# Level products and masked copies of a chunked linear recurrence, cut to the blocks that the masks can keep

### What is the reference?

```python
def _hgrn2(q, k, v, logf, s0):          # chunks of 64 tokens
    tril = jnp.tril(jnp.ones((c, c), dtype=bool))
    def step(S, inp):
        qc, kc, vc, gc = inp
        b = jnp.cumsum(gc, axis=2)
        diff = b[:, :, :, None, :] - b[:, :, None, :, :]
        decay = jnp.exp(jnp.where(tril[:, :, None], diff, -jnp.inf))
        A = jnp.einsum('bhtk,bhsk,bhtsk->bhts', qc, kc, decay)
        o = jnp.einsum('bhts,bhsv->bhtv', A, vc) + jnp.einsum('bhtk,bhkv->bhtv', qc * jnp.exp(b), S)
        bl = b[:, :, -1:, :]
        S = jnp.exp(bl[:, :, 0, :, None]) * S + jnp.einsum('bhsk,bhsv->bhkv', kc * jnp.exp(bl - b), vc)
        return S, o
```

### What does the change do?

The product of a level is computed only on blocks in which its mask has entries: the two 64x64 diagonal halves for levels 0 to 4, two 32x32 blocks for level 5, one 64x64 block for level 6. The masked copies cover the two diagonal halves for levels 0 to 5 and the one block for level 6; the copy of the diagonal (s = t) stays whole.

```diff
--- before.py
+++ after.py
@@ -996,6 +996,14 @@
                     pe.wait_ge(mx_a.sem, mx_a(l, f"m {n}"))
 
                 Zq = Z[:, Z_HQ:Z_HQ + 4, :]
+                def level_blocks(i):
+
+                    if i < 5:
+                        return [(h, h) for h in halves]
+                    if i == 5:
+                        return [(slice(r, r + 32), slice(r + 32, r + 64)) for r in (0, 64)]
+                    return [(halves[0], halves[1])]
+
                 pe.wait_ge(hg_v.sem, hg_v(l, "f"))
                 for t in range(2):
                     for h in range(4):
@@ -1016,8 +1024,10 @@
                             pe.wait_ge(hg_v.sem, hg_v(l, f"a {i - 2}" if i >= 2 else "a diag"))
                         for t in range(2):
                             for h in range(4):
-                                x = m[:, h, t * 128:t * 128 + 128]
-                                last = mm(ps[:, b + t, h * 128:h * 128 + 128], x, x, start=True, stop=True)
+                                for s, q in level_blocks(i):
+                                    x = m[:, h, t * 128 + s.start:t * 128 + s.stop]
+                                    y = m[:, h, t * 128 + q.start:t * 128 + q.stop]
+                                    last = mm(ps[s, b + t, h * 128 + q.start:h * 128 + q.stop], x, y, start=True, stop=True)
                     else:
                         for h in range(4):
                             last = mm(ps[:, 6, h * 128:h * 128 + 128], m[:, h, 0:128], m[:, h, 128:256], start=True, stop=True)
@@ -1858,9 +1868,17 @@
 
                     ve.wait_ge(hg_p.sem, hg_p(l, "a diag" if i < 0 else f"a {i}"))
                     rest()
+                    if i < 0:
+                        areas = [(slice(0, 128), slice(0, 128))]
+                    elif i < 6:
+                        areas = [(h, h) for h in halves]
+                    else:
+                        areas = [halves]
                     for t in range(2):
-                        nc.vector.copy_predicated(AT[:, t, :, :], lvl[:, level:level + 1, :].to_broadcast([128, 4, 128]),
-                                                  ps[:, banks + t, :].rearrange("p (h t) -> p h t", h=4))
+                        for s, q in areas:
+                            w = q.stop - q.start
+                            nc.vector.copy_predicated(AT[s, t, :, q], lvl[s, level:level + 1, q].to_broadcast([s.stop - s.start, 4, w]),
+                                                      ps[s, banks + t, :].rearrange("p (h t) -> p h t", h=4)[:, :, q])
                     ve.drain().then_inc(hg_v.sem, hg_v.mark("a diag" if i < 0 else f"a {i}"))
 
                 def left_out(rounds):
```

### Where does the old version spend its time?

How to read it: one execution, slowest core, us unless ns; L and a number is a source line. 1 busy time by engine, 2 the same in 40 slices (tenths; PEclk the granted TensorE clock), 3 DMA queues, 4 the chain that set the end, 5 groups by cost and what they waited for, 6 DMA issues and landing times.

```text
span 1004.3 us, 16669 instructions
## 1 busy us (share of the span) xinstructions
PE 956.5 (95%) x6058; PEld 775.0 (77%) x6058; DVE 481.1 (48%) x1350; ACT 303.3 (30%) x657; POOL 132.4 (13%) x258
## 2 busy tenths in 40 slices
PE   8999989999999979999999999899999997989998
PEld 6888768877777767888888886688676866778887
DVE  4223588877746303124240345898785562041331
ACT  2135413237633112320111463222576311133000
POOL 0510000002031442000060000000020404500000
PEclk9999999999999989999999999999999999899999
DMA  7544635344197797334454446352443949952432
GB/s 256 200 170 153 211 152 210 106 156 169 42 314 264 289 379 255 136 126 136 158 175 139 151 138 261 141 197 85 148 158 100 374 168 380 374 190 87 161 133 86
DMA packets 56212, 188.96 MB, mean 188 GB/s; under 512 B 9154, under 2 KB 22850, under 8 KB 43586
## 3 DMA queue, kind: packets, MB, share of 16 engines
q1 hardware_dynamic: 42850, 138.56, 39.5%
q0 software_dynamic: 12992, 49.16, 12.9%
q10 hardware_dynamic: 288, 0.18, 0.1%
HBM read 177.47 MB, written 18.77 MB: 195 GB/s over the span
## 4 chain that ended last, share of the span: by engine, by line
PE 80%; DMA 7%; DVE 5%; ACT 3%; issue 2%; DVEq 2%; SPq 2%; ACTq 1%
PE ps L876 23%; PE ps L992 16%; PE ps L1328 9%; DMA arena<-in_pages_kv_dram 6%; PE ps L1336 6%; PE ps L1221 4%; PE ps L1020 3%; PE ps L865 2%; PE ps L1299 2%; PE ps L1132 2%; PE ps L1120 2%; PE ps L1100 1%; PE ps L1200 1%; PE ps L903 1%; PE ps L888 1%
## 5 line engine op out<-in xcount | busy, mean ns | idle before, releaser
L876 PE MATMUL ps<-hT,slab 128*128 128x264 f32 (+1 forms) x1184 | 272.8, 389 | 0.0
L876 PEld LDWEIGHTS ps<-hT,slab 128*128 128x128 f32 (+1 forms) x1184 | 224.4, 191 | 39.9 <-issue 2.1
L992 PE MATMUL ps<-hT,slab 128*128 128x264 f32 x768 | 182.9, 395 | 1.7 <-DVEq L2085 1.7
L992 PEld LDWEIGHTS ps<-hT,slab 128*128 128x128 f32 x768 | 145.6, 193 | 34.1 <-issue 3.3
L1348 ACT ACTIVATE arena<-ps 128x512 f32<-128x512 f32 (+21 forms) x152 | 69.7, 484 | 194.4 <-PE ps L876 70.1
L1328 PE MATMUL ps<-Y,slab 128*128 128x264 f32 x384 | 85.8, 386 | 0.0
L1328 PEld LDWEIGHTS ps<-Y,slab 128*128 128x128 f32 x384 | 73.0, 190 | 12.5
L1221 PEld LDWEIGHTS ps<-arena,w 128*128 128x128 f32 x512 | 61.1, 199 | 11.7 <-issue 10.0
L1221 PE MATMUL ps<-arena,w 128*128 128x128 f32 x512 | 64.1, 285 | 0.0
L1740 DVE SCALAR_TENSOR_TENSOR arena<-arena,small 128x264 f32<-128x264 f32 x26 | 11.0, 490 | 110.7 <-ACT arena L1423 110.7
L1336 PE MATMUL ps<-arena,slab 128*128 128x264 f32 x256 | 57.5, 387 | 2.3 <-DVEq L2225 2.3
(11 more groups left out here) (360 smaller groups left out, 1196.6 us busy)
## 6 DMA issues: line engine op xcount, KB each, us to landing
slab<-in_weights_dram SPq DMA_DIRECT2D x86, 1024.0 KB, 4.9
arena<-in_pages_kv_dram SPq DMA_DIRECT2D x64, 256.0 KB, 11.3
arena<-in_pages_kv_dram POOLq DMA_DIRECT2D x64, 256.0 KB, 8.2
arena<-in_pages_kv_dram POOLq DMA_DIRECT2D x64, 128.0 KB, 6.2
arena<-in_pages_kv_dram SPq DMA_DIRECT2D x64, 128.0 KB, 8.7
out_dram<-in_state_win_dram POOLq DMA_DIRECT2D x2, 4088.0 KB, 27.8
arena<-in_state_hgrn_dram SPq DMA_DIRECT2D x2, 2048.0 KB, 10.1
out_dram<-arena POOLq DMA_DIRECT2D x2, 2048.0 KB, 7.5
```

The lines of the kernel that those rows point to most:

```text
L876: last = mm(ps[0:job[3], n % 2, 0:LT], v[:, k, job[2]:job[2] + job[3]], hT[:, k, :], start=(k == 0), stop=(k == KD - 1))
L992: last = mm(ps[:, bank, 0:LT], v[:, k, (d % 2) * 128:(d % 2) * 128 + 128], hT[:, k, :], start=(k == 0), stop=(k == KD - 1))
```

### How fast was the old version?

| | before |
|---|---|
| median of 3 runs | 1007.67 us (1002.5 to 1008.3) |
| profiled execution: time, span | 1005.99 us, 1004.3 us |
| TensorE matmul busy | 956.5 us, 95% |
| TensorE weight load busy | 775.0 us, 77% |
| VectorE busy | 481.1 us, 48% |
| ScalarE busy | 303.3 us, 30% |
| level products in the chain that ended last | 3% |

### What was predicted before the run?

TensorE was taken as the bound, only just ahead of VectorE; dearer copies, less VectorE's 0.46 us lead, cost about 0.4 us a layer, 0.9 with dearer products. Two layers: +0.8 to +1.8 us, forecast 1008.5 us, range 1004 to 1012.

### Did it help?

Run time stayed within half a per cent, up by 0.43%.

The kernel with the change took 1011.84 us (median of 20 runs, 1008.28 to 1017.96); before took 1008.18 us in the 20 runs beside them (1002.50 to 1012.73). The ratio is 1.0043, 95% interval 1.0025 to 1.0061: about 4.3 us slower by the ratio, 3.7 us between the medians.

A forecast was written before the change was run, and what follows sets the result against it.

The forecast's parts named there:

- TensorE is the bound, but only just, and VectorE's factors come next: Level rounds: TensorE starts products 5.35 us apart; VectorE's factors for the far product end 0.46 us ahead of it.
- four quarter copies cost 0.14 us more than two whole ones: VectorE's masked copies: about 1.48 us against 1.34 at six levels, +0.84 us before the far product.
- the gain of levels 5 and 6 turns into a wait for VectorE: Far product: starts about 0.4 us later, however short levels 5 and 6 become (about 1.0 us each).
- the products of levels 0 to 4 cost 1.9 to 2.3 us instead of 1.78: TensorE's level products: 32 half-width instructions instead of 16, at 59 to 72 ns each, adding 0.1 to 0.5 us a level.
- The way to the other side: Small copies no dearer, halves' products overlapping: TensorE keeps 1.6 us and more a layer, 1003.5 us; faster by over 1%: 0.02.
- The total: Both layers: far product later by about 0.4 us, 0.9 with dearer products; together +0.8 to +1.8 us, about 0.1%.

### Why was the prediction wrong?

The main cause of the measured outcome is the masked copies on VectorE. With the copies cut and the products left whole the kernel was as slow as with the full change (1012.30 us, ratio 1.0044 against 1.0043), and the recurrence as long (39.44 and 39.97 us against 39.47 and 39.97; 37.53 before).

- Step "TensorE is the bound, but only just, and VectorE's factors come next": right. In the second layer VectorE's factors were done 0.46 us before the far product (687.71 and 688.17), and that lead is what came off the loss: VectorE's path became 2.8 us longer, less 0.4 is the 2.4 us that this layer lost. In the first layer the lead was 1.02 us (factors done at 192.37, far product at 193.39), and 1.9 us were lost. About 0.1 us of a lead can't be used up: in these traces the product starts that long behind the factors even when it waits for them.
- Step "four quarter copies cost 0.14 us more than two whole ones": this is the term that failed. It took 0.34 us from start to start for each copy, from two additions in a row that both ran on all 128 partitions. (With the 0.42 us that such an addition lasts, four make 3 x 0.34 + 0.42 = 1.44 us and not the 1.48 of the forecast, a slip that does not matter here.) The copies alternate between rows 0 to 63 and 64 to 127, and took 0.46 us each: +0.47 us a level instead of +0.14, six times in each layer, 2.8 us instead of 0.84. With the same four copies ordered so that the half changes once, a level took 1.57 us instead of 1.81, and the recurrence was 1.5 us shorter in each layer; two copies on one half alone took 0.77, with the 0.34 us from start to start that had been assumed. The Trainium skill, page "VectorE: DVE Perf Modes", section "Two Vector instructions with no wait between them", has a model for this: an instruction whose input or output starts in another quadrant of 32 partitions than the last one's is held until every earlier one has finished. The trace agrees: 0.44 to 0.47 us from start to start, a whole duration, where the half changes, and 0.34 to 0.36 where it does not.
- A term that the sum did not have: in levels 1 to 5 the first quarter copy, which changes the half too, started 0.07 us later, some 0.4 us a layer. It did not show in the total, since VectorE's path after the change lacked an idle stretch of about 0.35 us that it had before. That the copies' 2.8 us alone match the longer path is luck in that respect.
- Step "the gain of levels 5 and 6 turns into a wait for VectorE": right, and for most of the other levels too. TensorE's level and far products waited 11.9 us for VectorE in the profiled execution, against 0.2 before. Level 5 took 0.63 us and level 6 1.07, against about 1.0 each in the forecast.
- Step "the products of levels 0 to 4 cost 1.9 to 2.3 us instead of 1.78": wrong in direction, without effect on the time. They took 1.08 us, 34 ns for each instruction. The estimate came from products of about the same shape (72 ns each) that all write the same 64 rows of the result. Level 6 shows the difference inside one kernel: its 16 instructions of 64x64, all for rows 0 to 63, took 1.07 us, 67 ns each; the 32 of the other levels, which alternate between the two halves of the result, took 1.08. The Trainium skill, page "TensorE: Matmul & The Clock Gate", section "Part 3: Packing small matmuls — row/col tiling", says that matmuls on different tiles of the array run at once; the trace agrees, with 34 ns against 67.
- The way to the other side (small copies no dearer, halves' products that overlap, 1.6 us and more of each layer kept, 1003.5 us): its half on the products came true, its half on the copies did not. With the products cut and the copies left whole the kernel took 1003.51 us, and that this is nearly the same number is chance: the recurrence became 0.9 and 0.4 us shorter in the two layers and not 1.6 each.
- The total: forecast +0.4 to +0.9 us a layer, measured +1.9 and +2.4. With 0.47 in place of 0.14 the same sum gives 2.8 - 0.46 = 2.3 us for the second layer. The forecast was 0.8 us above before and no change that can be told from the spread. The measured time, 1011.84 us, lies inside the stated 1004 to 1012, but the kernel is slower, clear of the noise, by about 4.3 us (ratio 1.0043, interval 1.0025 to 1.0061).

With the products cut and the copies left whole the kernel gained: ratio 0.9966 (0.9934 to 0.9999). Of the 2.8 us between the means, the fit over all runs gives about half to a higher mean clock (0.9809 against 0.9792) and 1.4 ± 1.0 us to the kernel, which is what the recurrence became shorter by (0.9 and 0.4 us). TensorE was freed of 0.51 us in a round and could keep only what it had trailed behind VectorE. The faster products could not have paid for the copies here: VectorE's path was 39.8 us long with the small products and with the whole ones.

### What carries over to other kernels?

When two engines alternate in a loop and one is only a microsecond or less ahead of the other, price what a change does to both. Here six levels of +0.47 us on VectorE counted in full but for its lead of 0.4 to 0.9 us, and 0.70 us off most products of TensorE counted for nothing. Cutting a masked copy to half the partitions saved nothing here (0.72 us against 0.73), and cutting it to half the elements on each of two halves of the partitions does the same work in twice the instructions; only an area that goes away altogether, as in level 6 here (0.77 us for 1.35), is a saving. If VectorE instructions on different partitions must follow each other, group them so that the partitions change as seldom as possible (1.57 us against 1.81 for the same four copies).

### What did the runs show of the hardware?

- Predicated copies that alternate between two halves of the partitions don't overlap: 0.44 to 0.47 us from start to start for 64x256, 0.01 us behind the end of the one before, against 0.34 to 0.36 on the same half. 64x512 takes as long as 128x512 (0.72 and 0.73 us).
- Float32 products of 64x64 that alternate between the two halves of the result's partitions take 34 ns an instruction, those on one half alone 67 ns; of 32x32, alternating between rows 0 to 31 and 64 to 95 of the result, 20 ns (0.63 us for 32). Whole 128x128 ones took 111 ns.
- The projection behind a small product held TensorE 0.2 us longer (3.76 instead of 3.56 us), so a saving of 0.70 us in the product was 0.51 us in the round. Why it did, no run shows.
- Runs of one kernel follow the mean granted clock, about 0.83 us for 0.001 of it, more than the effects of several of these kernels. By my estimate from that slope, groups of ten runs with mean clocks of 0.976 and 0.981, as here, are off from each other by some 4 us for that alone.
